# Sparse attention heads: masks added in VectorE's maximum pass, compressed keys between two branches, copies and evictions in another order

## The chip, the cores and the metric

The kernel runs on one core of a Trainium2 chip. Its time is the device time of one execution in microseconds (us); the median of three runs is given. Engines: TensorE (PE; PEld is its weight load), VectorE (DVE), ScalarE (ACT), GpSimd (POOL), SyncE (SP), which issues the DMAs.

## The reference, cut to what matters

A model of two blocks in float32 on 256 tokens. The part that the change touches is the sparse attention of the second block: 16 heads of width 128 in 4 groups that share keys and values, and three branches, each with its own softmax and a gate.

```python
# t: the positions of a block of 128 queries; per head: q [128, 128]
s_c = einsum(q, k_cmp) * scale                 # 15 compressed keys, one for 32 tokens every 16
p_c = where(valid_c, softmax(where(valid_c, s_c, NEG)), 0.0)
s_s = einsum(q, k_selected) * scale            # 16 blocks of 64 keys; with 256 tokens: all up to t
p_s = where(valid_s, softmax(where(valid_s, s_s, NEG)), 0.0)
s_w = einsum(q, k_window) * scale              # a window of 512 keys; with 256 tokens: all up to t
p_w = softmax(where(valid_w, s_w, NEG))
o = g0 * (p_c @ v_cmp) + g1 * (p_s @ v_selected) + g2 * (p_w @ v_window)
y = (silu(gate) * o) @ w_out
```

With 256 tokens the selected and the window branch differ in their keys and values only. Query block 0 (128 tokens) sees 128 keys of each, block 1 sees 256, and the diagonal block is causal.

## The kernel before

All weights come as 173 tiles of 128 x 2048 float32 in one order (`TILES`) into a ring of three. ScalarE rounds a tile to its high part `WH` (L1320), VectorE makes the low part `WL` (L1686, "split"), and TensorE makes three matmuls of each product (L795 to L797). `upto(key)` in ScalarE's and in VectorE's program works until two tiles past `key` are done. TensorE needs both parts of a tile (`w_split`) and releases its place (`w_used`).

PSUM has two rings of four banks, A and B. `plan_banks` writes down who uses them in which order and which engine releases each; a bank's next user waits for the release of the use four places earlier in its ring. Every engine's program is a list in a fixed order with semaphores between them: `ready` waits for TensorE's result, `free` releases a bank, `is_free` waits for a release.

The sparse heads are a loop over s from 0 to 16 or 17 on each engine, from about 994 to 1165 us:

- TensorE, step s (L1258 on): the scores of head s into two banks, `Ss` and `Sw` (L1264 to L1271, eight matmuls, four of them add a mask by a product of the identity with a bfloat16 mask); transposes of the probabilities of head s-1 into `Ts` and `Tw` (L1277, L1278); one tile, either of the query and gate projections (`nq`, `ng`) of a later pair of heads or, from step 14 on, of the output projection `no`; at last the output of head s-1 into `On` (L1292 to L1295). After step 16 come the other tiles of `no`.
- VectorE, step s (L2227 on): in even steps it scales a gate tile (L1747); it evicts the output of head s-2 from `On` with the gate (L2234); maxima of the scores of head s, five reductions (L2243 to L2247); their product with minus the scale (L2249); copies of `Ts` (L2256, L2257); the low part of output s-2 (L2260); then it waits for the exps, and scales the probabilities (L2264 to L2275); one split (L1686). From step 13 on this split is of a tile of `no`: step 13 makes the one of TensorE's step 14, and so on to step 16, whose split is for the tile that follows step 16.
- ScalarE, step s (L1640 on): the high part of output s-2 (L1643); in turns a gate's tanh or the copy of queries (L1629, L1617); six exps from PSUM into the probabilities in SBUF, with sums (L1651); copies of `Tw` (L1661, L1662); one rounding (L1320).

The keys of a group lie in `kall` as 256 selected, 256 window and 16 compressed columns. Query block 0 is `q0`, block 1 is `q1_`.

Of the kernel before, what the change touches and what calls it, by code (L numbers as in the profile page):

```python
# [10 lines left out]
ALU = mybir.AluOpType  # L11
# [115 lines left out]
def plan_banks():  # L127
# [208 lines left out]
def program(nc, wstream, cmpw, params, consts, ident_in, x_in, mem_in, xT_in, memT_in, p_in, b_f, g_final, final_norm, out):  # L336
    NT = len(TILES)
    with ExitStack() as ctx:
# [34 lines left out]
        cmpb = sb("cmpb", [P, TT * CMP_S], BF16)  # L373
# [69 lines left out]
        def shifted(j, g):  # L443
# [44 lines left out]
        NSA_SEGMENTS = [(1, 0, 1, 0, P, "Ss", 0), (2, 0, 2, 0, P, "Ss", P), (1, 1, 1, P, T, "Ss", T),  # L488
                        (0, 0, 0, 0, CMP_S, "Sw", T + CMP_S), (0, 1, 0, CMP_S, CMP_S, "Sw", T), (2, 1, 2, P, T, "Sw", 0)]
# [55 lines left out]
        max_done = sem("max_done")  # L545
        exp_done = sem("exp_done")
# [220 lines left out]
        def _(pe):  # L767
# [490 lines left out]
            for s in range(NSA_H + 1):  # L1258
                if s < NSA_H:
                    h, g, qh = s, s // 4, qb[:, (s // 2) % 2, (s % 2) * T:(s % 2) * T + T]  # L1260
                    oS, oW = take(("Ss", s)), take(("Sw", s))
                    is_free(pe, ("nq", s // 2))
                    q0, q1_, k = qh[:, 0:P], qh[:, P:T], kall[:, g, :]
                    mm(oS[:, 0:T], q0, k[:, P:P + T], start=True, stop=False)  # L1264
                    mm(oS[:, 0:T], identb[:, :], causb[:, :], start=False, stop=True)
                    mm(oS[:, T:2 * T], q1_, k[:, 0:T], start=True, stop=False)
                    mm(oS[:, T:T + P], identb[:, :], causb[:, 0:P], start=False, stop=True).then_inc(aux_done, 1)
                    mm(oW[:, 0:T + CMP_S], q1_, k[:, T:KALL], start=True, stop=False)
                    mm(oW[:, P:T], identb[:, :], causb[:, 0:P], start=False, stop=False)
                    mm(oW[:, T + CMP_S:T + 2 * CMP_S], q0, k[:, 2 * T:KALL], start=False, stop=False)  # L1270
                    mm(oW[:, T:T + 2 * CMP_S], identb[:, :], cmpb[:, :], start=False, stop=True).then_inc(aux_done, 1)  # L1271
# [35 lines left out]
        def _(act):  # L1307
# [326 lines left out]
            free(act_fn(kall[:, :, 2 * T:KALL], B(("kct",))[:, 0:64].rearrange("p (g c) -> p g c", g=NSA_G), ACT.Copy), ("kct",), "act")  # L1634
# [5 lines left out]
            for s in range(NSA_H + 2):  # L1640
# [5 lines left out]
                if s < NSA_H:  # L1646
                    e = s % 2
                    act.wait_ge(*max_a.next())
                    for br, i, dst, b, w, name, a in NSA_SEGMENTS:
                        c = 8 * e + 2 * br + i  # L1650
                        ins = act_fn((pC, pS, pW)[dst][:, e, b:b + w], B((name, s))[:, a:a + w], ACT.Exp, bias=stat[:, c:c + 1],  # L1651
                                     scale=rs_n[:, i:i + 1], accum_out=stat[:, 16 + c:17 + c])
                        if (br, i) == (1, 1):
                            free(ins, ("Ss", s), "act")
                    free(ins, ("Sw", s), "act")
                if 0 <= s - 1 < NSA_H:
# [5 lines left out]
                    free(act_fn(ptC[0:CMP_S, P:T], o[0:CMP_S, 384:512], ACT.Copy), ("Tw", s - 1), "act")  # L1662
                if s and (s + 1) // 2 < 8:
# [10 lines left out]
        def _(dve):  # L1674
# [310 lines left out]
            link(copy(cmpb[:, :], const("cmpmask")))  # L1985
# [180 lines left out]
            def keys(name, j):  # L2166

                g = slice(2 * j, 2 * j + 2)
                if name == "kw":
                    scaled((name, j), kall[:, g, T:2 * T])  # L2170
# [42 lines left out]
            stt(hs, hth, 1.0, hx, ALU.add, ALU.mult).then_inc(dve_for_pe, 1)  # L2213
            link(nc.vector.memset(ptC, 0.0))
# [11 lines left out]
            upto(("ng", 0))  # L2226
            for s in range(NSA_H + 2):  # L2227
# [3 lines left out]
                if s >= 2:  # L2231
                    h = s - 2
                    ready(dve, ("On", h))
# [214 lines left out]
```

## Time and profile before

| | |
|---|---|
| median of 3 runs | 1230.78 us (1228.75 to 1232.34) |
| profiled execution, its own time | 1231.83 us |
| its span | 1230.0 us |
| mean granted clock of TensorE | 0.991 |
| busy in the span: PE, PEld | 1186.9 us (96%), 1060.3 us (86%) |
| busy in the span: DVE, ACT | 856.3 us (70%), 598.2 us (49%) |

How to read it: busy time of matmuls is modelled, as they are pipelined, so the starts of successive rows tell more of TensorE than their durations. A row "x2" is two instructions. "128*128 128x256" is the weights' shape and the moving data's. The span is from the first to the last instruction; the time around it, 1.8 us here, belongs to the execution too.

### The profile page before, as it was taken

Reading aid. Unit: us, or ns where it says so; the run is one execution under the profiler, and the core shown is the slowest. Engines: PE = TensorE matmul, PEld = TensorE weight load, DVE = VectorE, ACT = ScalarE, POOL = GpSimd, SP = SyncE. Lnnn points to the kernel's source line nnn. Section 1 sums busy time; section 2 is a strip of 40 time slices with the busy share of each in tenths; the row PEclk is TensorE's granted clock in tenths of the full one; section 3 lists DMA queues with packets and bytes.
Section 4 is the critical chain, followed back from the end, with each engine's and each line's share of the span. In section 5 each row is a group of like instructions: output and inputs, shape, how many; then the busy total and the mean of one; then the engine's idle time right before and its main releaser. Section 6 shows DMA issues by size and latency. Waiting matters only on the chain.

```text
span 1230.0 us, 19214 instructions
## 1 busy us (share of the span) xinstructions
PE 1186.9 (96%) x7966; PEld 1060.3 (86%) x7966; DVE 856.3 (70%) x1310; ACT 598.2 (49%) x933; POOL 26.6 (2%) x39
## 2 busy tenths in 40 slices
PE   6899899999999999999999999999999999999997
PEld 6868798999889879899999978878799789999885
DVE  5994678877776657888778856665666247777664
ACT  6523545555554335555555334444543245555552
POOL 1300000000000000000000000000000000000000
PEclk9999899999999999999999999999999999999999
DMA  9651445555543223355554543544565432222351
GB/s 389 218 174 35 154 160 188 211 180 206 180 151 133 103 103 135 139 207 205 178 199 140 206 168 140 201 157 161 205 259 218 195 108 103 104 103 104 137 186 54
DMA packets 31399, 202.87 MB, mean 165 GB/s; under 512 B 4049, under 2 KB 4177, under 8 KB 8785
## 3 DMA queue, kind: packets, MB, share of 16 engines
q1 hardware_dynamic: 31312, 201.65, 45.3%
q8 instruction: 63, 1.03, 0.3%
q14 instruction: 24, 0.19, 0.0%
HBM read 198.24 MB, written 1.05 MB: 162 GB/s over the span
## 4 chain that ended last, share of the span: by engine, by line
PE 81%; DVE 10%; ACT 4%; issue 3%; DMA 1%; DVEq 0%; POOLq 0%; SPq 0%; ACTq 0%; POOL 0%
PE bank L795 23%; PE bank L796 22%; PE bank L797 22%; DVE WL L1686 3%; ACT WH L1320 3%; DVE work L1877 2%; PE bank L1294 1%; PE bank L1277 1%; PE bank L1220 1%; PE bank L1184 1%; PE bank L929 1%; DVE work L1831 1%; PE bank L1012 1%; DVE work L1827 1%; DMA xn<-cmpw 1%
## 5 line engine op out<-in xcount | busy, mean ns | idle before, releaser
L1686 DVE TENSOR_TENSOR WL<-RAW,WH 128x2048 fp32r<-128x2048 f32 x172 | 395.6, 2303 | 153.6 <-ACT WH L1320 152.5
L1320 ACT ACTIVATE WH<-RAW 128x2048 fp32r<-128x2048 f32 x172 | 328.1, 1911 | 204.0 <-PE bank L797 195.5
L795 PE MATMUL bank<-XH,WH 128*128 128x256 f32 x1264 | 363.0, 287 | 20.6 <-DVE WL L1898 11.9
L797 PE MATMUL bank<-XH,WL 128*128 128x256 f32 x1264 | 359.2, 284 | 0.0
L796 PE MATMUL bank<-XL,WH 128*128 128x256 f32 x1264 | 359.2, 284 | 0.0
L795 PEld LDWEIGHTS bank<-XH,WH 128*128 128x128 f32 x1264 | 244.0, 193 | 25.9 <-issue 12.8
L796 PEld LDWEIGHTS bank<-XL,WH 128*128 128x128 f32 x1264 | 244.2, 193 | 0.5
L797 PEld LDWEIGHTS bank<-XH,WL 128*128 128x128 f32 x1264 | 244.0, 193 | 0.0
L795 PE MATMUL bank<-WH,MH 128*128 128x512 f32 (+1 forms) x480 | 182.5, 380 | 5.0 <-DVE WL L1686 3.1
L796 PE MATMUL bank<-WL,MH 128*128 128x512 f32 (+1 forms) x480 | 179.6, 374 | 0.0
L797 PE MATMUL bank<-WH,ML 128*128 128x512 f32 (+1 forms) x480 | 179.4, 374 | 0.0
L795 PEld LDWEIGHTS bank<-WH,MH 128*128 128x128 f32 x480 | 91.1, 190 | 23.0 <-issue 5.7
L797 PEld LDWEIGHTS bank<-WH,ML 128*128 128x128 f32 x480 | 91.0, 190 | 16.2
L796 PEld LDWEIGHTS bank<-WL,MH 128*128 128x128 f32 x480 | 91.3, 190 | 14.7 <-issue 0.2
L795 PE MATMUL bank<-WH,XH 128*128 128x512 f32 x192 | 76.3, 397 | 0.0
L797 PE MATMUL bank<-WH,XL 128*128 128x512 f32 x192 | 74.8, 389 | 0.0
L796 PE MATMUL bank<-WL,XH 128*128 128x512 f32 x192 | 74.7, 389 | 0.0
L795 PE MATMUL bank<-MH,WH 128*128 128x256 f32 x208 | 61.3, 295 | 4.4 <-DVE ML L1715 3.7
L797 PE MATMUL bank<-MH,WL 128*128 128x256 f32 x208 | 60.2, 290 | 0.0
L796 PE MATMUL bank<-ML,WH 128*128 128x256 f32 x208 | 60.2, 289 | 0.0
L1651 ACT ACTIVATE work<-bank,stat,rs_n 128x128 f32<-128x128 f32 (+2 forms) x96 | 42.9, 462 | 23.8 <-DVE stat L2249 23.8
L1424 ACT ACTIVATE work<-work,par 128x256 f32<-128x256 f32 x88 | 47.4, 586 | 4.8 <-DVE work L1747 4.8
(295 smaller groups left out, 1490.8 us busy)
## 6 DMA issues: line engine op xcount, KB each, us to landing
RAW<-wstream SPq DMA_DIRECT2D x173, 1024.0 KB, 4.8
con<-cmpw SPq DMA_DIRECT2D x6, 512.0 KB, 5.7
xn<-cmpw SPq DMA_DIRECT2D x4, 512.0 KB, 7.9
con<-consts SPq DMA_DIRECT2D x1, 1681.0 KB, 11.8
work<-xT_in SPq DMA_DIRECT2D x1, 1024.0 KB, 4.9
x<-x_in SPq DMA_DIRECT2D x1, 1024.0 KB, 10.7
work<-mem_in SPq DMA_DIRECT2D x1, 1024.0 KB, 15.9
xn<-memT_in SPq DMA_DIRECT2D x1, 1024.0 KB, 11.5
```

The source lines that it names most:

```text
L795: mm(o, ah, bh, start=start, stop=False)
L796: mm(o, ah, bl, start=False, stop=False)
L797: return mm(o, al, bh, start=False, stop=stop)
L929: last = nc.tensor.transpose(o[j][:, kk * T + i * P:kk * T + (i + 1) * P], x[:, i, (2 * j + kk) * P:(2 * j + kk + 1) * P], ident)
L1012: mm(o[:, a:a + n], q1[h % 2][:, h // 2, t], k1[:, h // 2, 0:n], start=True, stop=False)
L1184: last = mm(o[:, :], sdt[:, h % 2, a:a + P], rv[:, m, :], start=(m == 0), stop=(m == i))
L1220: last = mm(o_cmp[r, 0:256], blocks[:, l, r], cmp_w[n % 2][2 * v + i // 4][:, c], start=(n == 0 and i == 0), stop=(n == 3 and i == 7))
L1320: act_fn(WH[:, t % RING, :], RAW[:, t % RING, :], ACT.Copy).then_inc(w_rounded, 1)
L1424: act_fn(fy[:, e, c], fu[:, e, c], ACT.Identity, bias=col(f"b_dw_f{l}", f), scale=col(f"w_dw_f{l}", 2 * 44 + f)).then_inc(act_for_dve, 1)
L1651: ins = act_fn((pC, pS, pW)[dst][:, e, b:b + w], B((name, s))[:, a:a + w], ACT.Exp, bias=stat[:, c:c + 1], scale=rs_n[:, i:i + 1], accum_o ...
L1686: tt(WL[:, t % RING, :], RAW[:, t % RING, :], WH[:, t % RING, :].bitcast(F32), ALU.subtract).then_inc(w_split, 1)
L1877: link(stt(conv[:, b, :], vpad[:, b, i - 1:i - 1 + T], tap(b, i - 1), conv[:, b, :], ALU.mult, ALU.add))
```

## The change

- Keys: the compressed ones now lie between the selected and the window ones, so that a matmul over neighbouring columns gives two branches.
- Scores: four matmuls in place of eight, of 144, 272, 256 and 128 columns. No mask is added by TensorE, and `cmpb` is gone.
- Maxima: six passes `tensor_tensor_reduce` in place of five reductions. Each adds a float32 mask from SBUF to the scores in PSUM, writes the sum where the probabilities will be, and puts its maximum in a column. The mask `diagonal` (128 columns of zeros, the causal block, 128 of zeros) is built once in `con`, ahead of the heads. VectorE, not ScalarE, now releases `Ss` and `Sw`. Before it overwrites a buffer it waits for the transposes of head s-2.
- Exps: they read the masked scores from SBUF and write in place; a semaphore of its own tells VectorE of them.
- ScalarE's order: the copies of `Tw` come ahead of the exps of the same step, not behind them.
- VectorE's order: up to step 13 the output of head s-2 is evicted at the start of step s, as before. From step 13 to step 16 the output of head s-1 is evicted in step s, behind the scaling and ahead of the split. (Step 13 does both.)

```diff
-            aux("B", ("Ss", s), "act")
-            aux("B", ("Sw", s), "act")
+            aux("B", ("Ss", s), "dve")
+            aux("B", ("Sw", s), "dve")
...
+        diagonal = con[:, 0:3 * P]
+        cmp_mask = const("cmpmask")
+        KEYS_SEL, KEYS_CMP, KEYS_WIN = slice(0, T), slice(T, T + CMP_S), slice(T + CMP_S, KALL)
+        NSA_SEGMENTS = [(1, 0, 1, 0, P, "Ss", 0, diagonal[:, P:2 * P]), (0, 0, 0, 0, CMP_S, "Ss", P, cmp_mask[:, CMP_S:2 * CMP_S]),
+                        (1, 1, 1, P, T, "Ss", P + CMP_S, diagonal[:, P:3 * P]),
+                        (0, 1, 0, CMP_S, CMP_S, "Ss", P + CMP_S + T, cmp_mask[:, 0:CMP_S]),
+                        (2, 0, 2, 0, P, "Sw", T, diagonal[:, P:2 * P]), (2, 1, 2, P, T, "Sw", 0, diagonal[:, 0:2 * P])]
...
-                    mm(oS[:, 0:T], q0, k[:, P:P + T], start=True, stop=False)
-                    mm(oS[:, 0:T], identb[:, :], causb[:, :], start=False, stop=True)
-                    mm(oS[:, T:2 * T], q1_, k[:, 0:T], start=True, stop=False)
-                    mm(oS[:, T:T + P], identb[:, :], causb[:, 0:P], start=False, stop=True).then_inc(aux_done, 1)
-                    mm(oW[:, 0:T + CMP_S], q1_, k[:, T:KALL], start=True, stop=False)
-                    mm(oW[:, P:T], identb[:, :], causb[:, 0:P], start=False, stop=False)
-                    mm(oW[:, T + CMP_S:T + 2 * CMP_S], q0, k[:, 2 * T:KALL], start=False, stop=False)
-                    mm(oW[:, T:T + 2 * CMP_S], identb[:, :], cmpb[:, :], start=False, stop=True).then_inc(aux_done, 1)
+                    at = P + CMP_S
+                    mm(oS[:, 0:at], q0, k[:, P:T + CMP_S], start=True, stop=False)
+                    mm(oS[:, at:at + T + CMP_S], q1_, k[:, 0:T + CMP_S], start=False, stop=True).then_inc(aux_done, 1)
+                    mm(oW[:, 0:T], q1_, k[:, KEYS_WIN], start=True, stop=False)
+                    mm(oW[:, T:T + P], q0, k[:, at + P:at + 2 * P], start=False, stop=True).then_inc(aux_done, 1)
...
+                if s < NSA_H:
+                    e = s % 2
+                    act.wait_ge(*max_a.next())
+                    for br, i, dst, b, w, *_ in NSA_SEGMENTS:
+                        c = 8 * e + 2 * br + i
+                        score = (pC, pS, pW)[dst][:, e, b:b + w]
+                        ins = act_fn(score, score, ACT.Exp, bias=stat[:, c:c + 1], scale=rs_n[:, i:i + 1],
+                                     accum_out=stat[:, 16 + c:17 + c])
+                    ins.then_inc(sparse_exp, 1)
...
+            link(nc.vector.memset(diagonal, 0.0))
+            sync()
+            link(copy(diagonal[:, P:2 * P], const("causal")))
...
+            EARLY_OUT = NSA_H - 3
+
+            def output(h):
+                e = h % 2
+                ready(dve, ("On", h))
+                free(stt(om[:, e, :], B(("On", h))[:, 0:T], 0.5, gs[:, (h // 2) % 2, e * T:e * T + T], ALU.mult, ALU.mult),
+                     ("On", h), "dve")
+                is_free(dve, ("On", h))
+                dve.drain().then_inc(dve_for_act, 1)
...
+                if 2 <= s <= EARLY_OUT:
+                    output(s - 2)
                 if s < NSA_H:
...
                     ready(dve, ("Sw", s))
-                    m3 = mx.rearrange("p (b i) -> p b i", b=3)
-                    link(nc.vector.tensor_reduce(m3[:, 1:3, 0], oS[:, 0:T].rearrange("p (b k) -> p b k", b=2), AX_X, ALU.max))
-                    link(nc.vector.tensor_reduce(mx[:, 3:4], oS[:, T:2 * T], AX_X, ALU.max))
-                    link(nc.vector.tensor_reduce(mx[:, 0:1], oW[:, T + CMP_S:T + 2 * CMP_S], AX_X, ALU.max))
-                    link(nc.vector.tensor_reduce(mx[:, 1:2], oW[:, T:T + CMP_S], AX_X, ALU.max))
-                    link(nc.vector.tensor_reduce(mx[:, 5:6], oW[:, 0:T], AX_X, ALU.max))
+                    if s >= 2:
+                        ready(dve, ("Tw", s - 2))
+                    for br, i, dst, b, w, name, a, mask in NSA_SEGMENTS:
+                        ins = nc.vector.tensor_tensor_reduce((pC, pS, pW)[dst][:, e, b:b + w], B((name, s))[:, a:a + w], mask, 1.0, -3e38,
+                                                             ALU.add, ALU.max, mx[:, 2 * br + i:2 * br + i + 1])
+                        if (br, i) == (0, 1):
+                            free(ins, ("Ss", s), "dve")
+                        elif (br, i) != (2, 1):
+                            link(ins)
+                    free(ins, ("Sw", s), "dve")
                     sync()
+                    is_free(dve, ("Sw", s))
...
-                    is_free(dve, ("Sw", s))
+                    dve.wait_ge(sparse_exp, s + 1)
...
                     ins.then_inc(prob_done, 1)
+                if EARLY_OUT <= s <= NSA_H:
+                    output(s - 1)
                 if s and (s + 1) // 2 < 8:
                     upto((("ng", "nq")[s % 2], (s + 1) // 2))
                 elif s >= NSA_H - 1:
```

## Rows read from the trace of the kernel before

**Rows 1.** Stretches, heads 2 to 13: busy time of each engine, granted clock, DMA.
```profile
1013.60:1136.07 122.47, 122.47 (x936) 114.64 (x935) 87.00 (x241) 71.94 (x204) 0.00 (x0) 1.00 0.29 104
```

**Rows 2.** Waits of TensorE, 990 to 1230 us: total, times, longest.
```profile
PE bank L1277 <- DVE work L2275: 1.0, 1, 1.0
```

**Rows 3.** Timeline of TensorE, step 3, scores to tile: start, duration, engine, line.
```profile
1023.81 0.60 PE L1264 MATMUL bank<-work 128*128 128x256 f32 x2
...
1024.35 0.60 PE L1266 MATMUL bank<-work 128*128 128x256 f32 x2
...
1024.78 0.22 PE L1267 MATMUL bank<-causb,identb 128*128 128x128 bf16 x1
1024.84 0.68 PE L1268 MATMUL bank<-work 128*128 128x272 f32 x2
1025.35 0.22 PE L1269 MATMUL bank<-causb,identb 128*128 128x128 bf16 x1
...
1025.63 0.53 PE L1277 MATMUL bank<-ident,work 128*128 128x128 f32 x3
...
1026.46 0.36 PE L795 MATMUL bank<-XH,WH 128*128 128x256 f32 x1
```

**Rows 4.** Timeline of VectorE, step 3 to the maxima of step 4.
```profile
1025.82 0.42 DVE L2243 TENSOR_REDUCE stat<-bank 128x2 f32<-128x256 f32 x1 [1.01 <-PE bank L1271]
...
1027.10 0.17 DVE L2249 SCALAR_TENSOR_TENSOR stat<-stat,rs_n 128x6 f32<-128x6 f32 x1
...
1030.53 1.28 DVE L2275 TENSOR_SCALAR work<-work,stat 128x16 f32<-128x16 f32 x6
...
1032.41 2.29 DVE L1686 TENSOR_TENSOR WL<-RAW,WH 128x2048 fp32r<-128x2048 f32 x1 [0.59 <-ACT WH L1320]
...
1035.22 0.41 DVE L2234 SCALAR_TENSOR_TENSOR xn<-bank,work 128x256 f32<-128x256 f32 x1
...
1036.05 0.42 DVE L2243 TENSOR_REDUCE stat<-bank 128x2 f32<-128x256 f32 x1 [0.42 <-PE bank L1271]
```

**Rows 5.** Timeline of ScalarE, step 3.
```profile
1027.30 0.46 ACT L1651 ACTIVATE work<-bank,stat,rs_n 128x128 f32<-128x128 f32 x1 [1.51 <-DVE stat L2249]
...
1027.66 0.19 ACT L1651 ACTIVATION_READ_ACCUMULATOR work<-bank,stat,rs_n 128x1 f32 x1
1027.75 0.45 ACT L1651 ACTIVATE work<-bank,stat,rs_n 128x128 f32<-128x128 f32 x1
...
1029.95 0.50 ACT L1661 ACTIVATE work<-bank 128x384 f32<-128x384 f32 x1
...
1030.48 1.90 ACT L1320 ACTIVATE WH<-RAW 128x2048 fp32r<-128x2048 f32 x1
```

**Rows 6.** Timelines of VectorE and ScalarE, ahead of the heads.
```profile
928.78 0.76 DVE L2176 TENSOR_TENSOR work<-bank,rb 128x256 f32<-128x256 f32 x2
...
985.43 0.38 ACT L1621 ACTIVATE xn<-bank 128x256 f32<-128x256 f32 x1 [7.23 <-PE bank L1220]
985.85 0.42 ACT L1623 ACTIVATE xn<-xn 128x256 f32<-128x256 f32 x1
```

**Rows 7.** Timelines of VectorE and TensorE, steps 15 to 17.
```profile
1154.90 2.29 DVE L1686 TENSOR_TENSOR WL<-RAW,WH 128x2048 fp32r<-128x2048 f32 x1 [0.59 <-ACT WH L1320]
...
1157.11 0.42 DVE L2234 SCALAR_TENSOR_TENSOR xn<-bank,work 128x256 f32<-128x256 f32 x1
...
1157.66 0.56 DVE L2256 COPY work<-bank 128x384 f32<-128x384 f32 x1
...
1160.39 2.29 DVE L1686 TENSOR_TENSOR WL<-RAW,WH 128x2048 fp32r<-128x2048 f32 x1 [1.65 <-ACT WH L1320]
...
1164.80 0.42 DVE L2234 SCALAR_TENSOR_TENSOR xn<-bank,work 128x256 f32<-128x256 f32 x1 [2.12 <-PE bank L1295]
...
1157.24 0.50 PE L795 MATMUL bank<-WH,MH 128*128 128x512 f32 x1
...
1164.52 0.47 PE L795 MATMUL bank<-WH,MH 128*128 128x512 f32 x1
```

More of the change, by code:

```diff
@@ L372, in program @@
         cum3 = sb("cum3", [P, T], BF16)
-        cmpb = sb("cmpb", [P, TT * CMP_S], BF16)
         hbglu = sb("hbglu", [P, 2 * NMB])
@@ L545, in program @@
         max_done = sem("max_done")
+        sparse_exp = sem("sparse_exp")
         exp_done = sem("exp_done")
@@ L1633, in _ @@
             ready(act, ("kct",))
-            free(act_fn(kall[:, :, 2 * T:KALL], B(("kct",))[:, 0:64].rearrange("p (g c) -> p g c", g=NSA_G), ACT.Copy), ("kct",), "act")
+            free(act_fn(kall[:, :, KEYS_CMP], B(("kct",))[:, 0:64].rearrange("p (g c) -> p g c", g=NSA_G), ACT.Copy), ("kct",), "act")
             ready(act, ("vcm",))
@@ L1645, in _ @@
                     (gate, queries)[s % 2]((s + 1) // 2)
[L1646 to L1655, printed above, removed]
                 if 0 <= s - 1 < NSA_H:
@@ L1984, in _ @@
             link(copy(causb[:, :].rearrange("p (a b) -> p a b", a=2), const("causal").unsqueeze(1).to_broadcast([P, 2, P])))
-            link(copy(cmpb[:, :], const("cmpmask")))
             link(ts(hgn[:, :], col("ret_gn"), 0.5, None, ALU.mult))
@@ L2169, in keys @@
                 if name == "kw":
-                    scaled((name, j), kall[:, g, T:2 * T])
+                    scaled((name, j), kall[:, g, KEYS_WIN])
                     return
@@ L2230, in _ @@
                     gate_in(s // 2)
-                if s >= 2:
-                    h = s - 2
-                    ready(dve, ("On", h))
-                    free(stt(om[:, e, :], B(("On", h))[:, 0:T], 0.5, gs[:, (h // 2) % 2, e * T:e * T + T], ALU.mult, ALU.mult),
-                         ("On", h), "dve")
-                    is_free(dve, ("On", h))
-                    dve.drain().then_inc(dve_for_act, 1)
+                if 2 <= s <= EARLY_OUT:
+                    output(s - 2)
                 if s < NSA_H:
-                    oS, oW = B(("Ss", s)), B(("Sw", s))
                     mx = stat[:, 64 + 6 * e:70 + 6 * e]
                     ready(dve, ("Sw", s))
-                    m3 = mx.rearrange("p (b i) -> p b i", b=3)
-                    link(nc.vector.tensor_reduce(m3[:, 1:3, 0], oS[:, 0:T].rearrange("p (b k) -> p b k", b=2), AX_X, ALU.max))
-                    link(nc.vector.tensor_reduce(mx[:, 3:4], oS[:, T:2 * T], AX_X, ALU.max))
-                    link(nc.vector.tensor_reduce(mx[:, 0:1], oW[:, T + CMP_S:T + 2 * CMP_S], AX_X, ALU.max))
-                    link(nc.vector.tensor_reduce(mx[:, 1:2], oW[:, T:T + CMP_S], AX_X, ALU.max))
-                    link(nc.vector.tensor_reduce(mx[:, 5:6], oW[:, 0:T], AX_X, ALU.max))
+                    if s >= 2:
[8 more added lines that the diff above has]
+                    free(ins, ("Sw", s), "dve")
                     sync()
+                    is_free(dve, ("Sw", s))
                     stt(stat[:, 8 * e:8 * e + 6].rearrange("p (b i) -> p b i", b=3), mx.rearrange("p (b i) -> p b i", b=3), -1.0,
```

2 lines of the change are left out of this document (removed).

## Prediction

> **What bounds the kernel now.** I went first to the stretches, since the change touches only the sparse heads. Between the scores of head 2 and those of head 14 TensorE is busy for the whole stretch at a granted clock of 1.00 (the 2.4 GHz level), while VectorE and ScalarE have about a third of it free [rows 1]. The view of waits then asks whether TensorE ever waits for them: from the start of the heads to the end of the program it does so once, 1.0 us in the first head, for the scaled probabilities [rows 2]. So each head costs what TensorE has in it, 10.23 us (from the maxima at 1025.82 to the next at 1036.05), and a microsecond taken from TensorE is a microsecond of the end as long as the VectorE/ScalarE loop keeps up. How much that loop has to spare is read in the timelines of VectorE and ScalarE over one head: VectorE waits 1.01 us for scores in an odd head and 0.42 us in an even one [rows 4]. The two together, 1.43 us per two heads, are its margin. Last I looked at the final heads, where TensorE turns to the output projection and needs VectorE's splits one by one [rows 7].
>
> I write step s for the turn in which the scores of head s are taken. TensorE's turn is: scores of s, transposes of s-1, one projection tile, output of s-1. VectorE's is: maxima of s, copies, scaling, one split WL, for the tile of TensorE's next turn where it is an output-projection tile.
>
> **Scores on TensorE.** Before, the eight matmuls last from 1023.81 to 1025.63, 1.82 us [rows 3]. A float32 score matmul of 256 columns takes 0.43 us (1024.35 to 1024.78), so 1.68 ns a column. The 272-column one takes 0.51 where its columns give 0.46: the short mask matmul in front of it (0.06) is too short to hide its weight load. After, four matmuls of 144, 272, 256 and 128 columns remain: 800 columns, as before, none of them short: 800 x 1.68 ns = 1.34 us. Saved: 0.48 us a head. Bounds: 0.40 if the 272-column one keeps its 0.51 and the small ones round up, 0.52 if the transposes behind them also lose their exposed weight load. I take 0.48, because the exposed loads stand next to short matmuls only.
>
> Not all 16 heads give it. In step 0 VectorE reaches the scores late, behind a split, and TensorE then waits for the probabilities of head 0 [rows 2]. Whatever the scores of heads 0 and 1 save is waited away there. 14 x 0.48 = 6.7 us.
>
> **Maxima on VectorE.** Five reductions over 800 columns took 1.28 us (1025.82 to 1027.10) [rows 4]. Now six passes over the same 800 columns also read a mask from SBUF and write the masked scores to SBUF. The trace has no such instruction. Nearest rows: a two-input pass from PSUM and SBUF over 256 columns starts its successor after 0.35 us (0.76 for two, of which the last is 0.41) [rows 6], hardly more than a reduction, so the low end is +0.1, for the sixth pass; nothing less, as no column goes. If the maximum is read out by a separate instruction as ScalarE's sums are, each takes 0.09 more (1027.66 to 1027.75) [rows 5]: +0.64. If each cost the whole 0.19 of that read-out: +1.25. I take +0.4, between the first two; 0.1 to 1.25 go into the range. The Trainium skill (VectorE: DVE Perf Modes, Two Vector instructions with no wait between them) says that an operation which also writes its accumulator is two instructions. By that rule the sum would use 0.64 in place of 0.4, and the end would be 0.2 us later; no row of this case shows one on VectorE.
>
> **Exps and copies on ScalarE.** The exps now read SBUF instead of PSUM. A 256-column activation from SBUF takes 0.42 against 0.38 from PSUM [rows 6], so 6 x 0.04 = +0.24 us. The copies of the transposes (0.53 us, 1029.95 to 1030.48) go ahead of the exps, into ScalarE's wait for the maxima, 1.51 us [rows 5]. From first exp to split it was 5.11 us (1027.30 to 1032.41): exps 2.65, copies 0.53, rounding 1.9. Now it is 2.65 + 0.24 + 1.93 = 4.82; the scaling path (1027.30 to 1030.53 + 1.28 = 4.51, now 4.75) fits below. The loop gains 0.29 and loses the maxima's surplus.
>
> **Does the loop keep up?** Margin per two heads: 1.43, less TensorE's 2 x 0.48, plus 2 x 0.29 = 1.05 us, less twice the surplus. At +0.4 it is +0.25: TensorE stays the bound. From a surplus of 0.52 on VectorE is slower than TensorE. The first head pays at once: its probabilities come 0.4 + 0.24 = 0.64 us later, and TensorE waits for them. Cost 0.6. Removed PSUM releases by ScalarE, the other key layout, the waits on transposes of s-2 and the mask's memset and copy cost nothing: they are done long before or fall into idle VectorE time ahead of the heads; without that cover the memset and copy would be under a microsecond.
>
> **The last evictions.** The output of head s-1 is finished by TensorE at the very end of its turn s. From step 13 on VectorE now evicts it in turn s, ahead of that turn's split. So VectorE, done with scaling, stands and waits for the end of TensorE's turn, and the split that TensorE's next turn needs is queued behind. Call that end t. The last eviction shows the time to start: TensorE goes on at 1164.52, VectorE starts at 1164.80, 0.28 us. Its successor is issued 0.55 us after it (1157.11 to 1157.66). A split started at 1154.90 lets TensorE's tile start at 1157.24, 2.34 us later [rows 7]. Sum: the tile can start at t + 3.17. TensorE could start it:
> - turns 14 and 15: after scores 1.34 and transposes about 0.8, at t + 2.13; it waits 1.0 twice.
> - turn 16: there are no scores. Before, its transposes began at 1156.26 and its tile at 1157.24, 0.98 later, with the split under way since 1154.90. Now the tile starts at t + 3.17 and not at t + 0.98; it waits 2.2.
> - after turn 16: neither scores nor transposes; it wants the tile at once, at 1164.52 before, and its split had started at 1160.39. It waits 3.2.
>
> Together 7.4 us. The eviction also releases a bank that the transposes take; the view of waits shows none for it today, so nothing is credited. Queued behind the late split too are the next maxima, but their probabilities have a gemm tile to arrive in. The other bound for this term is 0, if the order does not bind. ScalarE's rounding is ahead in all four, and the weight loads with it. Nothing after absorbs a stall, because TensorE waits for nothing to the end [rows 2].
>
> **Sum.** -6.7 + 0.6 + 7.4 = +1.3 us. On the profiled execution that is 1231.83 + 1.3 = 1233.1 us (span 1230.0, 1.8 around it); the median of the runs lies 1.05 us lower, 1230.78, so 1232.0 us for the median.
>
> **Rivals.**
> - **The evictions hold nothing up.** If the last term is zero, because the splits turn out to be ahead of need, the gain of the scores stays: -6.7 + 0.6 = -6.1, 1224.7 us; if half of it is, 1228.4. For it: two of the four tiles have a turn's scores and transposes in between. Against it: the order on VectorE is in program order, and in turn 16 the split was only just in time already.
> - **Slower: the masking passes become the bound.** From a surplus of 0.52 us a head VectorE is slower than TensorE, and once it has used up the room of the probabilities TensorE waits in every head. That room: they are ready 0.19 (1025.63 to 1025.82), 1.48 (to 1027.30) and 4.75 us after the end of the scores, 6.42 plus the surplus, and wanted after a period of 10.23 - 0.48 = 9.75, so 3.3 us less the surplus. At a surplus of 1.1: 0.58 x 12 = 7.0 of drift, 2.2 absorbed, 4.8 waited, 0.7 more in head 0: 1232.0 + 5.5 = 1237.5 us. For it: a new instruction, and 16-column passes that are mostly fixed cost. Against it: the two-input row costs what a reduction does. The Trainium skill (Vector Engine (DVE) Microarchitecture Reference, Points that are easy to get wrong) says that the accumulating two-source form halves its rate when both sources are float32 in SBUF. Here one lies in PSUM, so by its words it does not apply; if it did, the surplus would be about 1.1 and this rival would be the outcome.
> - **The scores save less than said**, if weight loads and not columns set their time: at 0.40 a head 5.6 saved, 1233.1 us, still no change to measure.
>
> **How the numbers follow.** Under 0.3% (3.7 us) this kernel's runs can't be told from no change. Forecast, with the third rival, 0.62: its own range is 1229.5 to 1234.5. Evictions free, 0.16, of which 0.14 falls beyond 0.3% faster. Masking passes the bound, 0.22, nearly all beyond 0.3% slower. A few hundredths of the forecast lie outside as well: faster 0.17, same 0.59, slower 0.24. The range cuts into both rivals: 1226.5 to 1236.5 us.
>
> **What would show it.** Scores to transposes 1.34 us in place of 1.82, and a period of 9.75 us for heads 3 to 12 with TensorE unbroken. On VectorE six passes, from first start to the small product behind them 1.3 to 1.9 us. The copies ahead of the exps. The wait for probabilities in the first head 2 us or more. Four waits of TensorE's projection matmuls for splits, about 1, 1, 2 and 3 us, and VectorE idle before the last four evictions, waiting for the output matmuls. It goes wrong if the six passes take over 1.8 us (slower), or if those four waits are missing (faster).

## Result, and the profile after

| | before | after |
|---|---|---|
| median (of 6 runs each) | 1229.17 us (1228.75 to 1232.34) | 1234.34 us (1231.75 to 1235.24) |
| ratio to before, 95% interval | | 1.0034 (1.002 to 1.0048) |
| profiled execution, its span | 1231.83, 1230.0 us | 1234.89, 1233.1 us |
| mean granted clock | 0.991 | 0.989 |

The changed kernel is 4.2 us slower by the ratio (2.5 to 5.9). The bound of 0.3% that the prediction set for no change lies inside this interval. The time is inside the range, 2.3 us above the forecast of 1232.0. As a change the miss is 2.9 us (4.2 measured, 1.3 forecast). It looks smaller in the time only because the kernel before has a median of 1229.17 over six runs where the forecast started from 1230.78 over three.

**Stretches.** I cut both profiled executions at the same events of TensorE: start of the scores of head 0, first transposes of head 0 behind their wait, scores of head 2, scores of head 14, first tile of the output projection, the tile behind the last eviction, last matmuls. Columns: stretch; its length; busy time and number of instructions on PE, PEld, DVE, ACT, POOL; granted clock; share and rate of DMA. Before:

```profile
994.46:1005.18 10.72, 9.73 (x72) 8.73 (x73) 6.09 (x17) 5.53 (x15) 0.00 (x0) 1.00 0.18 50
1005.18:1013.58 8.40, 8.40 (x66) 8.20 (x67) 5.52 (x17) 5.07 (x15) 0.00 (x0) 1.00 0.46 159
1013.58:1136.34 122.76, 122.76 (x939) 114.90 (x937) 87.30 (x241) 71.94 (x204) 0.00 (x0) 1.00 0.29 104
1136.34:1138.99 2.65, 2.65 (x22) 2.15 (x21) 2.23 (x5) 0.94 (x2) 0.00 (x0) 1.00 0.37 56
1138.99:1164.52 25.53, 25.53 (x134) 21.34 (x131) 16.74 (x42) 13.32 (x35) 0.00 (x0) 1.00 0.35 124
1164.52:1220.10 55.58, 55.58 (x256) 46.10 (x255) 30.21 (x29) 25.41 (x30) 0.89 (x2) 1.00 0.35 130
```

After:

```profile
993.22:1004.39 11.17, 8.73 (x65) 8.31 (x65) 6.24 (x26) 5.76 (x15) 0.00 (x0) 1.00 0.25 67
1004.39:1014.28 9.89, 9.89 (x67) 9.69 (x67) 6.51 (x25) 5.33 (x15) 0.00 (x0) 0.83 0.34 119
1014.28:1131.00 116.72, 116.72 (x891) 112.81 (x890) 86.74 (x322) 75.57 (x204) 0.00 (x0) 1.00 0.30 109
1131.00:1134.91 3.91, 2.39 (x18) 1.98 (x17) 3.58 (x8) 0.64 (x2) 0.00 (x0) 1.00 0.00 0
1134.91:1166.16 31.25, 25.51 (x127) 21.22 (x127) 17.81 (x57) 16.85 (x39) 0.00 (x0) 0.99 0.28 101
1166.16:1223.20 57.04, 57.04 (x253) 47.19 (x254) 29.58 (x28) 23.05 (x28) 0.90 (x2) 0.97 0.35 129
```

Row by row the differences are +0.45, +1.49, -6.04, +1.26, +5.72 and +1.46 us, together +4.34. The third row is the gain: 12 heads at 9.73 us each, TensorE unbroken. The fourth and fifth are waits: PE is busy 2.39 of 3.91 us and 25.51 of 31.25, where it was busy throughout. The second and sixth have no waits (busy equals length) and yet are longer: there the granted clock is 0.83 and 0.97.

**Waits** of TensorE in the changed kernel, 980 to 1234 us; columns: line, what it waited for, total, times, longest. Before, one row stood here that belongs to the heads [rows 2].

```profile
PE bank L800 <- DVE WL L1687: 5.7, 3, 2.9
PE bank L1279 <- DVE work L2287: 2.4, 1, 2.4
PE bank L800 <- DVE xn L1748: 1.5, 1, 1.5
```

L800 is the first matmul of a projection tile, L1687 the split, L2287 the scaled probabilities, L1748 the scaling of a gate tile.

**TensorE, step 3**, timeline of the changed kernel, against [rows 3]: four score matmuls, then the transposes, then the tile.

```profile
1024.00 0.41 PE L1270 MATMUL bank<-work 128*128 128x144 f32 x2
1024.25 0.62 PE L1271 MATMUL bank<-work 128*128 128x272 f32 x2
1024.71 0.59 PE L1272 MATMUL bank<-work 128*128 128x256 f32 x2
...
1025.36 0.49 PE L1279 MATMUL bank<-ident,work 128*128 128x128 f32 x3
...
1026.15 0.36 PE L800 MATMUL bank<-XH,WH 128*128 128x256 f32 x1
```

1024.00 to 1025.36 is 1.36 us in place of 1.82. The 272-column matmul now takes 0.46 (to 1024.71) where it took 0.51 behind a short one.

**VectorE, step 3**, timeline of the changed kernel, against [rows 4]:

```profile
1025.56 0.29 DVE L2252 CUSTOM_DVE_ANT_0 work<-bank,con 128x128 f32<-128x128 f32 x1 [0.55 <-PE bank L1273]
1025.78 0.08 DVE L2252 DVE_READ_ACCUMULATOR2_ANT stat<- 128x1 f32 x1
1025.78 0.17 DVE L2252 CUSTOM_DVE_ANT_0 work<-bank,con 128x16 f32<-128x16 f32 x1
...
1026.52 0.42 DVE L2252 CUSTOM_DVE_ANT_0 work<-bank,con 128x256 f32<-128x256 f32 x1
1026.87 0.08 DVE L2252 DVE_READ_ACCUMULATOR2_ANT stat<- 128x1 f32 x1
...
1027.05 0.17 DVE L2261 SCALAR_TENSOR_TENSOR stat<-stat,rs_n 128x6 f32<-128x6 f32 x1
...
1032.11 2.29 DVE L1687 TENSOR_TENSOR WL<-RAW,WH 128x2048 fp32r<-128x2048 f32 x1
...
1035.58 0.29 DVE L2252 CUSTOM_DVE_ANT_0 work<-bank,con 128x128 f32<-128x128 f32 x1 [0.25 <-DVE xn L2235]
```

Each of the six masking passes has a read-out of its maximum behind it, 0.08 us, and the next pass starts together with the read-out (both at 1025.78). To its read-out a pass of 128 columns takes 0.22 us (1025.56 to 1025.78) and one of 256 takes 0.35 (1026.52 to 1026.87). The six, to the product behind them, take 1.49 us (1025.56 to 1027.05) in place of 1.28: a surplus of 0.21.

**ScalarE, step 3**, timeline of the changed kernel, against [rows 5]: copies first, then the exps, then the rounding.

```profile
1026.43 0.49 ACT L1653 ACTIVATE work<-bank 128x384 f32<-128x384 f32 x1 [0.44 <-PE bank L1280]
...
1027.26 0.50 ACT L1661 ACTIVATE work<-work,stat,rs_n 128x128 f32<-128x128 f32 x1 [0.18 <-DVE stat L2261]
...
1030.17 1.90 ACT L1322 ACTIVATE WH<-RAW 128x2048 fp32r<-128x2048 f32 x1
```

Six exps: 2.91 us (1027.26 to 1030.17) in place of 2.65.

**The last tile behind an eviction**, against [rows 7]. First the timeline of VectorE in the changed kernel:

```profile
1163.25 0.42 DVE L2235 SCALAR_TENSOR_TENSOR xn<-bank,work 128x256 f32<-128x256 f32 x1 [6.58 <-PE bank L1297]
1163.81 2.29 DVE L1687 TENSOR_TENSOR WL<-RAW,WH 128x2048 fp32r<-128x2048 f32 x1
```

Then that of TensorE:

```profile
1162.83 0.38 PE L1297 MATMUL bank<-work 128*128 128x128 f32 x2
1166.16 0.79 PE L800 MATMUL bank<-WH,MH 128*128 128x512 f32 x1 [2.94 <-DVE WL L1687]
1166.75 0.63 PE L801 MATMUL bank<-WL,MH 128*128 128x512 f32 x1
1167.17 0.63 PE L802 MATMUL bank<-WH,ML 128*128 128x512 f32 x1
```

VectorE has stood for 6.58 us, with the rounded tile that the split needs ready, because the eviction ahead of it needs the output of TensorE's turn. TensorE's last row of the turn starts at 1162.83 and its two matmuls take 0.22 us together, so the turn ends at 1163.05. The eviction starts 0.20 us later, the split 0.56 after it, the tile 2.35 after that, 3.11 in all. The tile's matmuls then start 0.42 us apart (1166.75 to 1167.17), where they start 0.23 apart at the 2.4 GHz level. The stretches of 2 us around it show why (same columns as above):

```profile
1164.00:1166.00 2.00, 0.00 (x0) 0.00 (x0) 2.00 (x1) 2.00 (x3) 0.00 (x0) 0.95 0.00 0
1166.00:1168.00 2.00, 1.84 (x4) 1.49 (x5) 2.00 (x3) 1.77 (x1) 0.00 (x0) 0.50 0.33 70
1168.00:1170.00 2.00, 2.00 (x8) 1.58 (x7) 1.86 (x2) 0.00 (x0) 0.00 (x0) 0.70 0.99 414
```

The granted clock falls to 0.50, the 1.2 GHz level, late in the wait; 0.70 in the third stretch says that it comes back about 3 us after work begins again. The same follows the 2.44 us wait of the first head: 0.84, 0.50 and 0.81 in the three stretches from 1004 to 1010.

### The profile page after: what moved, and what is told of

It reads as the page before. It is cut to its first block, busy times and chain, and to the rows that moved or that the text cites. A ratio compares the mean times of both kernels' runs of the same rounds, so it can differ in the third digit from the quotient of the medians.

```text
span 1233.1 us, 19229 instructions
## 1 busy us (share of the span) xinstructions
PE 1180.9 (96%) x7902; PEld 1058.4 (86%) x7902; DVE 859.4 (70%) x1423; ACT 603.7 (49%) x933; POOL 26.6 (2%) x39
## 3 DMA queue, kind: packets, MB, share of 16 engines
HBM read 198.24 MB, written 1.05 MB: 162 GB/s over the span
## 4 chain that ended last, share of the span: by engine, by line
PE 80%; DVE 11%; ACT 4%; issue 3%; DMA 1%; DVEq 0%; POOLq 0%; SPq 0%; POOL 0%; ACTq 0%
PE bank L800 23%; PE bank L801 22%; PE bank L802 22%; DVE WL L1687 4%; ACT WH L1322 3%; DVE work L1878 2%; PE bank L1296 1%; PE bank L1225 1%; PE bank L1189 1%; PE bank L934 1%; DVE work L1832 1%; PE bank L1279 1%; DMA xn<-cmpw 1%; DVE work L1828 1%; PE bank L1017 1%
## 5 line engine op out<-in xcount | busy, mean ns | idle before, releaser
L1687 DVE TENSOR_TENSOR WL<-RAW,WH 128x2048 fp32r<-128x2048 f32 x172 | 395.7, 2303 | 146.6 <-ACT WH L1322 143.9
L800 PE MATMUL bank<-XH,WH 128*128 128x256 f32 x1264 | 363.4, 287 | 20.8 <-DVE WL L1899 12.0
L800 PEld LDWEIGHTS bank<-XH,WH 128*128 128x128 f32 x1264 | 244.3, 193 | 26.1 <-issue 12.9
L800 PE MATMUL bank<-WH,MH 128*128 128x512 f32 (+1 forms) x480 | 182.6, 381 | 12.3 <-DVE WL L1687 8.9
L800 PEld LDWEIGHTS bank<-WH,MH 128*128 128x128 f32 x480 | 91.1, 190 | 31.0 <-issue 7.6
L800 PE MATMUL bank<-WH,XH 128*128 128x512 f32 x192 | 76.4, 398 | 0.0
L800 PE MATMUL bank<-MH,WH 128*128 128x256 f32 x208 | 61.3, 295 | 4.4 <-DVE ML L1716 3.7
L1661 ACT ACTIVATE work<-work,stat,rs_n 128x128 f32<-128x128 f32 (+1 forms) x96 | 46.6, 489 | 10.5 <-DVE stat L2261 10.5
```

The lines of the kernel that those rows point to most:

```text
L800: mm(o, ah, bh, start=start, stop=False)
L1661: ins = act_fn(score, score, ACT.Exp, bias=stat[:, c:c + 1], scale=rs_n[:, i:i + 1], accum_out=stat[:, 16 + c:17 + c])
L1687: tt(WL[:, t % RING, :], RAW[:, t % RING, :], WH[:, t % RING, :].bitcast(F32), ALU.subtract).then_inc(w_split, 1)
```

## The experiments

The theory after the result: the scores save 0.5 us in each of 14 heads; the four early evictions give 7.4 us or more back; and the two longest waits each bring a slow clock behind them. (The experiments bear the first two out; a slow clock came behind such waits in some executions only.) The rivals: the masking passes or the new order on ScalarE cost what is missing, and the slow clock is not the waits' doing. All edits are to the changed kernel, unless said. Every kernel was run against the kernel before on its chip; that median is 1229.94 us for the first four, 1229.86 for the next four and 1230.03 for the last two.

**1. Evictions late again.**

```diff
-                if 2 <= s <= EARLY_OUT:
+                if s >= 2:
                     output(s - 2)
...
-                if EARLY_OUT <= s <= NSA_H:
-                    output(s - 1)
```

> The changed kernel with the last evictions undone: the output of head s-2 is evicted at the start of step s to the end, all else as changed. Theory (late splits): the four waits of TensorE for splits, 7.96 us against what TensorE's own work asks, shrink to under 1.2 us together (the transposes of step 14 may wait some 0.5 us for a bank, the tile of step 16 0.2 us for its split), and with the last wait of 3.1 us goes the slow clock behind it, 1.46 us. So about 8.3 us off the changed kernel, -4 us against the kernel before, ratio 0.9967. Rival (evictions behind the splits make TensorE wait for banks as much): no gain over the changed kernel, ratio 1.0034.

Measured: 1225.72 us, ratio 0.9957 (0.9945 to 0.9969). The rest of the change is a gain of 5.3 us; with the evictions it is a loss of 4.2. That is 9.5 us between them, where 8.3 were expected. The waits of its trace:

```profile
PE bank L1279 <- DVE work L2287: 2.4, 1, 2.4
...
PE bank L1279 <- DVE xn L2235: 0.5, 1, 0.5
```

All waits for splits are gone. One of 0.5 us is new, in step 14: with the scores shorter, the transposes catch up with the eviction that frees their bank. The 2.4 us wait of the first head stands here too, up to 1003.64. The stretch behind it, in the columns of above:

```profile
1004.00:1006.00 2.00, 2.00 (x20) 1.98 (x18) 1.61 (x11) 1.26 (x5) 0.00 (x0) 1.00 0.89 338
```

The granted clock is 1.00. A wait of that length does not always bring the slow clock.

**2. Early evictions alone**, in the kernel before:

```diff
-                if s >= 2:
+                if 2 <= s <= EARLY_OUT:
                     output(s - 2)
...
+                if EARLY_OUT <= s <= NSA_H:
+                    output(s - 1)
```

> The kernel before with the last evictions alone changed. Theory: TensorE's tiles start 3.1 us after the end of the turn (3.9 in step 14, where a gate tile's scaling follows the split and releases a bank), where its work asks 2.65, 2.65, 0.98 and 0: waits of 1.3, 0.5, 2.1 and 3.1, 7.0 us, and 1.5 us of slow clock behind the last: +8.4 us, ratio 1.0068. Rival (the waits come of TensorE's shorter turns and the new maxima, not of the order): under 2 us, ratio under 1.0016.

Measured: 1237.28 us, ratio 1.0057 (1.0044 to 1.0071). Evictions alone cost 7.0 us (5.4 to 8.7), without any masking pass. Its waits:

```profile
PE bank L795 <- DVE WL L1686: 5.2, 3, 2.9
PE bank L795 <- DVE xn L1747: 1.0, 1, 1.0
```

Behind the last of them the clock is low here too, 0.61 from 1169 to 1171 us.

The four waits stand in this kernel behind masks and scores that take 0.5 us longer, so of their 8.0 us (below) 7.0 are left. With 1.5 for the clock 8.4 were expected. The profiled execution, whose clock did fall, shows that: from the first scores of the heads (994.46 us before, 992.89 here) to the end it takes 243.9 us in place of 235.5. The median is 1.4 us less, with 8.4 still in its interval.

**3. TensorE kept busy in the first wait**, by products that nobody reads, 2.1 us of them:

```diff
+                    if s == 1:
+                        for _ in range(18):
+                            mm(oS[:, 0:T], identb[:, :], causb[:, :], start=True, stop=True)
                     pe.wait_ge(*prob_a.next())
```

> The changed kernel with 18 extra mask matmuls (256 columns, bfloat16, about 2.0 us) into the bank of the transposes, where TensorE waits for the probabilities of head 0. They fill the wait and lengthen nothing. Theory (clock): TensorE idle for 2.44 us there makes its clock fall to 1.2 GHz for about 3 us of step 1; filled, the granted clock stays 1.00 and step 1 takes 8.4 in place of 9.89 us: 1.5 us off, ratio to before 1.0022. Rival (the slow matmuls of step 1 come of the transfers of compression and weight tiles, 274 to 305 GB/s just then): step 1 stays at 9.9 us, ratio 1.0034.

Measured: 1232.44 us, ratio 1.0021 (1.0011 to 1.003), 1.6 us less than the changed kernel by the ratios, though the intervals overlap. In its trace the wait left over is 0.4 us and step 1 runs at a clock of 1.00. That execution took 1234.5 us all the same, hardly less than the changed kernel's 1234.9. Its clock fell in another place, 1.5 us into the tile of turn 16, which had waited 2.08 us; in the columns of above:

```profile
1155.00:1158.00 3.00, 3.00 (x9) 2.32 (x8) 0.00 (x0) 0.00 (x0) 0.00 (x0) 0.51 0.78 328
```

From the start of that tile to the end of the turn it took 8.95 us, against 7.31 in the changed kernel. So the gain rests on the median alone.

**4. The first wait taken away**, by doing the split that precedes the heads behind the maxima of head 0:

```diff
-            upto(("ng", 0))
...
                         rs_n[:, :].unsqueeze(1).to_broadcast([P, 3, TT]), ALU.mult, ALU.mult).then_inc(max_done, 1)
+                if s == 0:
+                    upto(("ng", 0))
```

> The changed kernel with VectorE's split of the tile before the loop (2.3 us, ahead of the maxima of head 0) moved behind those maxima, into its wait for the exps. Theory: the maxima of head 0 start with the scores, about 2.9 us sooner; the wait for probabilities of 2.44 us goes, the slow clock of 1.49 us too: 3.9 us off the changed kernel, ratio to before 1.0002. If only the wait goes: 2.4 us off, 1.0014. Rival (the probabilities are held by ScalarE's rounding, not by the split): under 1 us off.

Measured: 1230.67 us, ratio 1.0007 (0.9997 to 1.0016). 3.3 us less than the changed kernel by the ratios (2.4 expected from the wait alone, 3.9 with the clock), and the wait for L2287 has gone from its trace. Its clock, too, fell behind the wait of 2.08 us (0.53 from 1151 to 1154 us), and not behind the last one.

**5. Experiments 1 and 4 together.**

> The changed kernel with both orders mended: evictions at the start of the next step to the end, and VectorE's split of the tile before the loop behind the maxima of head 0. Theory (the two add up): 8.6 us from the evictions and 3.7 from the split off 1234.3, so 1222 us, ratio to before 0.993. Left are a wait of about 0.5 us for a bank in step 14. Rival (the early start of the heads brings VectorE to its bound sooner and a part is given back in the loop): 1224 or more, ratio over 0.995.

Measured: 1220.91 us, ratio 0.9927 (0.9915 to 0.9939).

**6. Early evictions, but behind the turn's split**, with the edit of experiment 4:

```diff
-                if EARLY_OUT <= s <= NSA_H:
-                    output(s - 1)
                 if s and (s + 1) // 2 < 8:
                     upto((("ng", "nq")[s % 2], (s + 1) // 2))
                 elif s >= NSA_H - 1:
                     upto(("no", s - NSA_H + 1))
+                if EARLY_OUT <= s <= NSA_H:
+                    output(s - 1)
```

> As the run with both orders mended, but from step 13 to 16 the output of head s-1 is evicted in step s right behind the split, ahead of the next step's gate tile. Theory: the bank that the transposes of step 14 take is released 0.6 us sooner, so that the wait of 0.5 us for it goes: 0.5 us under the run with both orders mended, within its interval. Rival (an eviction in the same step costs in itself): a few us more.

Measured: 1221.26 us, ratio 0.9922 (0.9911 to 0.9934); span 1219.5. The 0.5 us wait of step 14, which experiment 5 still has, is gone from the trace. What costs is the place ahead of the split, not that the output is evicted a turn sooner: against experiment 4, which differs in that place alone, it is 10.5 us by the ratios. Experiments 5 and 6 are 9.0 and 9.6 us faster than the kernel before by the ratios and can't be told from each other: the best version of this change.

**7. ScalarE's copies behind the exps again**, with the edit of experiment 1.

```diff
-                if 0 <= s - 1 < NSA_H:
-                    o = B(("Tw", s - 1))
...
                     ins.then_inc(sparse_exp, 1)
+                if 0 <= s - 1 < NSA_H:
+                    o = B(("Tw", s - 1))
```

> The run with late evictions, but ScalarE's copies behind the exps again, as in the kernel before. Theory (the loop is near its bound): the split follows the exps 0.53 us later, the loop of VectorE and ScalarE grows from 19.2 to 20.2 us for two heads against TensorE's 19.4; 12 x 0.39 = 4.7 us of drift, of which some 3 are absorbed by the room of the probabilities, and the splits of the last heads come late: 2 to 4 us over the run with late evictions, ratio to before 0.997 to 0.999. Rival (the loop has room to spare and the copies' place is free): no change, 0.9957.

Measured: 1232.77 us, ratio 1.0024 (1.0015 to 1.0033), 8.2 us over experiment 1 by the ratios. I had expected 2 to 4. The wait of its trace that the others lack tells where:

```profile
PE bank L1294 <- ACT work L1663: 2.1, 4, 0.8
```

L1294 is the output product. It waits for the copies (L1662, L1663), four times in the later heads. I had let the loop drift until the probabilities, with over 3 us of room, were late. The copies have less room and were late first. And the loop drifts faster than I thought, because it had less to spare (below). Trace against trace, heads 2 to 13 take 4.7 us more than in experiment 1 and what follows them takes 2.1, of which 1.2 is the wait for the eviction in step 14 (1.7 us, where experiment 1 has 0.5). The other 1.5 is the clock: this execution has the slow clock behind the first wait, the one of experiment 1 has not.

**8. Dearer maxima**: two more 256-column reductions ahead of the six passes, into columns that nobody reads, with the edit of experiment 1.

```diff
+                    for n in range(2):
+                        link(nc.vector.tensor_reduce(stat[:, 76 + n:77 + n], B(("Sw", s))[:, 0:T], AX_X, ALU.max))
                     for br, i, dst, b, w, name, a, mask in NSA_SEGMENTS:
```

> The run with late evictions, with two more reductions of 256 columns (0.67 us together) ahead of the six masking passes of each head, into columns that nobody reads. It puts the surplus of the maxima at 0.21 + 0.67 = 0.88 us a head, over the 0.5 from which the prediction's slower rival decides. Theory: loop 10.27 us a head against 9.72: 6.6 us of drift, 2.4 absorbed, 4.2 waited, 0.7 more in head 0: 5 to 6 us over the run with late evictions, ratio to before about 1.000. Rival (VectorE still has room): 0.7 us over it, 0.9963.

Measured: 1234.29 us, ratio 1.0033 (1.002 to 1.0046); 9.3 us over experiment 1 by the ratios, where 5 to 6 were expected. Its waits:

```profile
PE bank L800 <- DVE WL L1687: 3.5, 6, 0.7
PE bank L1279 <- DVE work L2289: 3.1, 1, 3.1
```

From head 2 on three heads keep a period of 9.73 us on the room that there is; then two heads take 20.63 to 20.67, so 10.33 each. Without the reductions the loop's own time is 9.71 us a head (below), so they add 0.62. The wait of 3.1 us again has the slow clock behind it (0.59 and 0.56 from 1003 to 1007 us), which is 1.4 us of the part that was not expected. Trace against trace, heads 2 to 13 take 5.3 us more than in experiment 1, where 4.2 were expected, and head 0 takes the expected 0.7 more. Behind head 13 there are 2.4 us more that I had left out.

**9. TensorE kept busy in the last wait**, by 24 products that nobody reads:

```diff
                     last.then_inc(aux_done, 1)
+                    if s == NSA_H:
+                        for _ in range(24):
+                            mm(B(("Ts", s - 1))[:, 0:T], identb[:, :], causb[:, :], start=True, stop=True)
```

> The changed kernel with 24 extra mask matmuls (256 columns, bfloat16, about 2.7 us) behind the last output, where TensorE waits 3.1 us for the split of its next tile, into a bank whose content is no longer read. Theory (clock): the granted clock stays 1.00 behind the wait, and from the start of that tile to TensorE's end it takes 55.6 us as before and not 57.0: about 1.4 us off the changed kernel, ratio to before near 1.002. Rival (the slow tile comes of the weight transfers, 390 to 420 GB/s just then): no change, 1.0034.

Measured: 1232.42 us, ratio 1.002 (1.0011 to 1.0029). Timeline of TensorE at its last early eviction:

```profile
1161.30 2.78 PE L1301 MATMUL bank<-causb,identb 128*128 128x256 bf16 x24
1164.41 0.50 PE L800 MATMUL bank<-WH,MH 128*128 128x512 f32 x1 [0.33 <-DVE WL L1690]
1164.75 0.39 PE L801 MATMUL bank<-WL,MH 128*128 128x512 f32 x1
```

The tile starts 3.11 us after the end of the turn, as in the changed kernel, so nothing came sooner; only its matmuls run at full speed from the first on (0.34 us to the second, where it was 0.59), with a clock of 1.00. As a time, its interval overlaps that of the changed kernel. Nor does its trace decide: in experiment 4 the clock stayed at 1.00 behind the same wait with nothing to fill it.

**10. The last gate tile scaled in step 13**, ahead of the waiting eviction and split:

```diff
-                if s and s % 2 == 0 and s // 2 < 8:
+                if s and s % 2 == 0 and s // 2 < 7:
                     gate_in(s // 2)
...
+                if s == EARLY_OUT:
+                    gate_in(7)
                 if EARLY_OUT <= s <= NSA_H:
                     output(s - 1)
```

> The changed kernel with the last gate tile scaled in step 13, ahead of the waiting eviction, instead of in step 14 behind the split. Theory: the first tile of the output projection waits for that scaling (it releases the last of the four banks), so its start falls from 3.9 us after the end of TensorE's turn to the 3.1 us of the other three. Rival (the split alone sets it): it stays at 3.9.

One run, 1233.93 us. TensorE's timeline in step 14:

```profile
1129.38 0.41 PE L1270 MATMUL bank<-work 128*128 128x144 f32 x2
...
1132.58 0.47 PE L800 MATMUL bank<-WH,MH 128*128 128x512 f32 x1 [0.81 <-DVE WL L1687]
```

The tile starts 3.20 us after the scores in place of 3.91, and the row L1748 has gone from the waits. The single time says nothing of 0.7 us.

**The clock behind the waits**, over all profiled executions of the changed kernel and of these:

| TensorE's wait | executions with it | clock at the 1.2 GHz level behind it |
|---|---|---|
| 2.43 to 2.44 us, first head | 5 (changed kernel, 1, 7, 9, 10) | 3 (changed kernel, 7, 10) |
| 3.08 us, first head | 1 (8) | 1 |
| 2.07 to 2.08 us, ahead of the tile of turn 16 | 6 (changed kernel, 2, 3, 4, 9, 10) | 2 (3, 4) |
| 2.94 to 2.95 us, last eviction | 5 (changed kernel, 2, 3, 4, 10) | 4 (all but 4) |

Most of these falls last about 3 us of work and cost 1.4 to 1.6 us. The one behind the last wait in experiment 10 lasts some 6 us (0.50 from 1163 to 1169) and costs 2.8. In the kernel before, whose longest wait in the heads is 1.0 us, and in experiments 5 and 6 the clock stays at 1.00 from 980 to 1200 us.

## Why the prediction came out as it did

**Scores on TensorE:** right. 0.503 us a head in heads 2 to 13 (6.04 over 12), of which 1.82 - 1.36 = 0.46 lies in the scores and the rest in the transposes behind them, 0.79 us to the tile in place of 0.83. Forecast 0.48; over 14 heads 7.0 in place of 6.7. The reason given for the 272-column matmul fits: with no short matmul in front it takes 0.46, as its columns ask. But there was a second exposed load, at the transposes, that I had named as a bound only.

**Maxima on VectorE:** the surplus was 0.21 us, half of the 0.4 taken and within its bounds. The Trainium skill (VectorE: DVE Perf Modes, Two Vector instructions with no wait between them) says that such an operation is two instructions, and the trace agrees: it shows each read-out by a row of its own. But it runs beside the next pass (only behind the last one is it seen: 0.53 us to the product, where a reduction takes 0.45), and 0.64 would have been too much. The analogy with ScalarE's sums failed: there the successor starts 0.09 us after the read-out [rows 5], here together with it.

**Exps and copies on ScalarE:** exps +0.26, forecast 0.24. That the copies' new place matters was right, and dearer than I would have said: experiment 7.

**Does the loop keep up?** Yes, but only just, and here my reading of the trace was wrong. From first exp to split it is 4.85 us (1027.26 to 1032.11), forecast 4.82. With the measured surplus of 0.21 my sum gives a margin of 1.05 - 0.42 = 0.63 us per two heads. The timeline of VectorE in the changed kernel shows next to none:

```profile
1034.91 0.41 DVE L2235 SCALAR_TENSOR_TENSOR xn<-bank,work 128x256 f32<-128x256 f32 x1
...
1094.28 0.29 DVE L2252 CUSTOM_DVE_ANT_0 work<-bank,con 128x128 f32<-128x128 f32 x1 [0.25 <-PE bank L1280]
...
1113.70 0.29 DVE L2252 CUSTOM_DVE_ANT_0 work<-bank,con 128x128 f32<-128x128 f32 x1 [0.25 <-PE bank L1280]
```

Behind its eviction VectorE stands 0.25 us even where no result of TensorE is late (1034.91 + 0.41 to 1035.58, whose bracket in the step's timeline names the eviction itself). So, if the kernel before stands as long there, 0.25 us of each wait for scores was VectorE's own: of the 0.42 and 1.01 us in [rows 4] it had 0.17 and 0.76 to spare, 0.93 per two heads and not 1.43. (In that kernel VectorE is never late enough to show it, and the changed one waits for one more signal in this place.) That leaves 0.13, or 0.02 with the measured savings of 0.503 and 0.26 in place of 0.48 and 0.29. And in the later heads VectorE goes by its own time: 19.42 us for two heads (1094.28 to 1113.70) beside TensorE's 19.45. So the margin is 0.03, forecast 0.25, and would have been negative had the surplus been the 0.4 that I took; the two errors, 0.4 too much in passes and 0.5 too little in the loop, cancelled. That was luck. The small margin is part of why experiments 7 and 8 cost more than I expected of them. Experiment 8 also shows the rival of the masking passes right in its mechanism, at a surplus of 0.21 + 0.67 = 0.88: the period goes to 10.33. There the splits of the tiles hold TensorE, not the probabilities. The point from which it decides is a surplus of about 0.22, not 0.52.

**First head:** wait 2.44 us, stretch +0.45, forecast +0.6.

**The last evictions:** the mechanism was right and one release was missed. The tiles of turns 15, 16 and 17 start at t + 3.11 (1142.21 to 1145.32, 1152.63 to 1155.74, 1163.05 to 1166.16), against t + 3.17; the waits are 0.7, 2.1 and 2.9. The tile of turn 14 starts at 3.91, not 3.17, after the turn's end. I had followed what is queued behind the eviction only as far as the split. Behind the split stands the scaling of the last gate tile (L1748), and it releases the bank that this tile writes to. The timeline of VectorE in the changed kernel:

```profile
1131.20 0.42 DVE L2235 SCALAR_TENSOR_TENSOR xn<-bank,work 128x256 f32<-128x256 f32 x1 [1.55 <-PE bank L1297]
1131.76 2.29 DVE L1687 TENSOR_TENSOR WL<-RAW,WH 128x2048 fp32r<-128x2048 f32 x1
1133.97 0.69 DVE L1748 TENSOR_TENSOR xn<-bank,rb 128x512 f32<-128x512 f32 x1
```

TensorE's tile starts at 1134.91, when the split has been done since 1134.05.

Against what TensorE's own work asks (2.15, 2.15, 0.98 and 0 after t), the four are late by 1.76, 0.96, 2.13 and 3.11, 8.0 us together, forecast 7.4. Experiment 1 takes this term away, 9.5 us by the ratios with the clock behind it; experiment 2 puts it alone into the kernel before, 7.0 us. Experiment 10 removes the missed part.

**The step that was not there: TensorE's clock.** The sum let a wait cost its own length. So it had a term at nothing that makes up most of what was missed: 2.95 us between the two profiled executions. Behind the waits of 2.44 and 2.94 us the clock stood at the 1.2 GHz level and cost 1.49 and 1.46 us more, by the stretches. In experiments 3 and 9 TensorE worked through one of these waits and the release came no sooner; the clock stayed at 1.00 behind it and the times are 1.6 and 1.7 us lower by the ratios, though the intervals overlap. Each of these waits is free of the fall in some executions, and the fall can come behind another wait instead, so single traces prove little here. What tells the executions with a slow clock from those without is open, and that work in the wait prevents it is likely but not shown. On the counts of the table (3 of 5, 4 of 5, 2 of 6) the three waits would cost 0.9, 1.2 and 0.5 us in the mean, at 1.5 us a fall.

The account in the profiled executions: -7.04 scores, +0.45 first head, +7.96 evictions, +2.95 clock, makes +4.32, measured between the two traces +4.34. Forecast: -6.7, +0.6, +7.4, 0. The third rival (the scores save less) and the first (evictions free) are ruled out by the same rows.

## What to carry to other kernels

An instruction that waits at the head of a fixed order delays every release behind it (here a split and a bank), so list them all; behind the work that feeds the bottleneck the same eviction cost nothing that could be measured. A stall of TensorE of 2 to 3 us is priced with what may follow it, here mostly 1.5 us more at the lower clock. Before idle time ahead of an instruction is called margin, look for a place where nothing is late: what idles there too is the instruction's own price.

## What the runs showed of the hardware

- The clock fell to its lower level behind three of five TensorE waits of 2.44 us, four of five of 2.94 us, two of six of 2.08 us and one of one of 3.08 us. Each fall cost some 1.5 us, but one 2.8.
- A pass that adds a mask from SBUF to scores in PSUM, writes the sum and keeps its maximum takes, from its start to the product behind it at most 0.53 us for 256 columns, and 0.35 to its read-out, no more than the plain two-input pass [rows 6]. Its read-out of 0.08 us is hidden where another pass follows.
- In the changed kernel VectorE stood 0.25 us between an eviction and the next maxima with nothing else late, and 0.14 between an eviction and a split (1163.67 to 1163.81). That a longer wait for TensorE holds the same 0.25 is inferred.
- A float32 matmul of 272 columns took 0.51 us behind a mask product of 0.06 us and 0.46 behind a float32 one.
